# A hybrid decoder layer on one core: expert slots kept per 256 tokens instead of per half of 128

**Profile.** How to read it: one execution, slowest core, us unless ns; L and a number is a source line. 1 busy time by engine, 2 the same in 40 slices (tenths; PEclk the granted TensorE clock), 3 DMA queues, 4 the chain that set the end, 5 groups by cost and what they waited for, 6 DMA issues and landing times.

```text
span 1045.9 us, 17182 instructions
## 1 busy us (share of the span) xinstructions
PE 1001.6 (96%) x7371; PEld 519.8 (50%) x7371; DVE 315.3 (30%) x691; ACT 205.6 (20%) x407; POOL 61.7 (6%) x84
## 2 busy tenths in 40 slices
PE   6999999999999999999999999999999999999998
PEld 5888443579874555444743333333333333333343
DVE  2555802266636334112521111111111111111122
ACT  1200201215330563111301111111111111111111
POOL 5000600000052000000000000000000000000000
PEclk9999999999999999999999999999999999999999
DMA  7633342420022242656459999999999999999911
GB/s 226 236 139 138 125 161 81 161 81 1 1 81 80 81 154 88 232 186 246 190 192 414 421 421 421 421 421 421 421 420 421 420 421 421 421 421 421 421 42 41
DMA packets 60338, 264.41 MB, mean 253 GB/s; under 512 B 5921, under 2 KB 8338, under 8 KB 35346
## 3 DMA queue, kind: packets, MB, share of 16 engines
q1 hardware_dynamic: 58226, 259.77, 62.2%
q10 hardware_dynamic: 2080, 4.19, 1.1%
HBM read 262.91 MB, written 1.05 MB: 252 GB/s over the span
## 4 chain that ended last, share of the span: by engine, by line
PE 62%; DMA 32%; DVE 3%; ACT 1%; issue 1%; SPq 1%; POOL 0%; DVEq 0%; ACTq 0%; POOLq 0%
DMA arena<-in_we_up 31%; PE bank L722 23%; PE bank L1075 12%; PE bank L750 8%; PE bank L807 5%; PE bank L715 3%; PE bank L1117 3%; PE bank L1008 1%; ACT arena L546 1%; PE bank L1028 1%; PE bank L784 1%; PE bank L893 1%; SPq L408 1%; PE bank L874 1%; PE bank L1093 1%
## 5 line engine op out<-in xcount | busy, mean ns | idle before, releaser
L1075 PE MATMUL bank<-arena 128*32 128x512 f32 x2048 | 226.3, 593 | 17.9 <-DMA arena<-in_we_up 16.8
L722 PE MATMUL bank<-arena,actT 128*128 128x512 f32 x384 | 169.3, 596 | 0.0
L1075 PEld LDWEIGHTS bank<-arena 128*32 128x32 f32 x2048 | 69.7, 110 | 173.3 <-issue 154.4
L546 ACT ACTIVATE arena<-bank 128x512 f32<-128x512 f32 (+2 forms) x132 | 70.7, 571 | 247.0 <-PE bank L722 154.7
L722 PEld LDWEIGHTS bank<-arena,actT 128*128 128x128 f32 x384 | 71.4, 190 | 91.1 <-issue 90.3
L1093 PE MATMUL bank<-arena 128*32 128x512 f32 x1024 | 116.5, 595 | 0.0
L722 PE MATMUL bank<-arena 128*128 128x512 f32 x192 | 83.9, 595 | 2.0 <-ACT arena L546 2.0
L750 PE MATMUL bank<-actT,arena 128*128 128x256 f32 x384 | 83.8, 380 | 1.6 <-DVE actT L1156 1.6
L1526 DVE SCALAR_TENSOR_TENSOR arena<-arena,gslot,bank 128x256 f32<-128x256 f32 x32 | 15.4, 481 | 230.2 <-ACT arena L685 230.2
L750 PEld LDWEIGHTS bank<-actT,arena 128*128 128x128 f32 x384 | 72.6, 190 | 11.7 <-issue 2.0
L685 ACT ACTIVATE arena<-bank 128x256 f32<-128x256 f32 x32 | 12.3, 383 | 278.6 <-PE bank L1075 278.6
(11 more groups left out here) (226 smaller groups left out, 709.4 us busy)
## 6 DMA issues: line engine op xcount, KB each, us to landing
arena<-in_we_gate SPq DMA_DIRECT2D x32, 2048.0 KB, 17.4
arena<-in_we_up SPq DMA_DIRECT2D x32, 2048.0 KB, 21.9
arena<-in_we_down SPq DMA_DIRECT2D x32, 2048.0 KB, 20.2
arena<-in_w_in SPq DMA_DIRECT2D x17, 2048.0 KB, 7.6
arena<-in_w_branch_gdn SPq DMA_DIRECT2D x2, 2048.0 KB, 9.2
arena<-in_w_branch_fox SPq DMA_DIRECT2D x2, 2048.0 KB, 8.0
arena<-in_w_out SPq DMA_DIRECT2D x2, 2048.0 KB, 7.8
arena<-in_w_ple_gate ACTq DMA_DIRECT2D x2, 2048.0 KB, 22.3
```

The costliest lines, as they stand in the source:

```text
L546: a.activation(dst, ps(name)[:, 0:cols_used] if len(dst.shape) == 2 else ps(name)[:, 0:cols_used].rearrange("p (a b) -> p a b", a=dst.shap ...
L722: ins = t.matmul(o[:, :], lhs[:, c, n * P:n * P + P], w[:, c, :], start=(c == 0), stop=(c == KC - 1))
L1075: ins = t.matmul(bank[4][i * CAP:i * CAP + CAP, :], xg[:, c, i * CAP:i * CAP + CAP], w, start=(c == 0), stop=(c == KC - 1))
```

**Starting point.**

| | us |
|---|---|
| median of 3 runs | 1047.5 (1047.46 to 1047.64) |
| the profiled execution | 1047.64 |
| its span, first to last instruction | 1045.9 |
| PE busy | 1001.6 (96%) |
| DVE busy | 315.3 (30%) |
| ACT busy | 205.6 (20%) |
| chain that ended last: PE / DMA | 62% / 32% |

**Computes.**

```
scores = sigmoid(t @ w_router)                      # 256 x 64
idx    = top 8 of (scores + router_bias)            # 8 experts per token
gates  = selected scores / their sum * 2.5          # 256 x 64, zero where not chosen
hid_e  = silu(t @ we_gate[e]) * (t @ we_up[e]) * gates[:, e]    # 64 experts, 1024 -> 256
routed = sum over e of hid_e @ we_down[e]                       # 256 -> 1024
```

**Modification.**

`CAP` becomes 64 and an expert's list runs over all 256 tokens. A pair still has 128 slots, now ordered (expert, slot): two blocks of 64. The one-hot matrix has 128 slot columns for each half of the tokens. Everything that indexes slots follows.

```diff
-CAP = 32
+CAP = 64
-        onehot = sb("onehot", [P, NT * 2 * CAP], BF16)
-        own_gate = sb("own_gate", [P, 12])
-        gpart = sb("gpart", [P, 12])
+        onehot = sb("onehot", [P, NT, 2 * CAP], BF16)
...
-        spread = [at(B0 + 7168 + P * i, P) for i in range(2)]
+        spread = [at(B0 + 7168 + 256 * i, 256).rearrange("p (n t) -> p n t", n=NT) for i in range(2)]
...
-            og = own_gate[:, :].rearrange("p (b k) -> p b k", b=4)
-            seq(select(og, ones[:, 0:12].rearrange("p (b k) -> p b k", b=4), ALU.is_ge, 0.0, 0, [[-CAP, 4], [0, 3]], 1))
-            select(og, og, ALU.is_ge, 0.0, CAP - 1, [[CAP, 4], [0, 3]], -1).then_inc(gate_mask, 1)
...
             o = open_bank("rank")
-            t.matmul(o[:, 0:2 * NE], stri[:, :], chosen[:, :, :], start=True, stop=True)
-            close(t.matmul(o[:, 2 * NE:4 * NE], ones[:, :], chosen[:, :, :], start=True, stop=True), "rank")
+            for n in range(NT):
+                lo = n * NE
+                ins = t.matmul(o[:, lo:lo + NE], stri[:, :], chosen[:, n, :], start=True, stop=(n == 0))
+                if n == 1:
+                    ins = t.matmul(o[:, lo:lo + NE], ones[:, :], chosen[:, 0, :], start=False, stop=True)
+            for n in range(NT):
+                ins = t.matmul(o[:, 2 * NE:3 * NE], ones[:, :], chosen[:, n, :], start=(n == 0), stop=(n == 1))
+            close(ins, "rank")
...
                     for c in range(4):
-                        for n in range(NT):
-                            for k in range(3):
-                                ins = t.matmul(bank[5 + half][:, c * P + n * 2 * CAP:c * P + (n + 1) * 2 * CAP], hparts[:, k, n, (4 * half + c) * P:(4 * half + c + 1) * P],
-                                               onehot[:, n * 2 * CAP:(n + 1) * 2 * CAP], start=(k == 0), stop=(k == 2))
+                        for i, (k, n) in enumerate((k, n) for k in range(3) for n in range(NT)):
+                            ins = t.matmul(bank[5 + half][:, c * P:c * P + P], hparts[:, k, n, (4 * half + c) * P:(4 * half + c + 1) * P],
+                                           onehot[:, n, :], start=(i == 0), stop=(i == 5))
...
             def places(e2):
-                t.transpose(bank[7][:, DE:DE + CAP * 2].bitcast(BF16), onehot[:, :], identb[:, :])
-                t.matmul(bank[7][:, 400:412], onehot[:, :], gparts[:, :, e2, :], start=True, stop=True).then_inc(place_filled, 1)
+                b16 = bank[7][:, DE:DE + P].bitcast(BF16)
+                for n in range(NT):
+                    t.transpose(b16[:, n * P:n * P + P], onehot[:, n, :], identb[:, :])
+                for n in range(NT):
+                    ins = t.matmul(bank[7][:, 400:406], onehot[:, n, :], gparts[:, n, e2, :], start=(n == 0), stop=(n == 1))
+                ins.then_inc(place_filled, 1)
 
             def add_to_tokens(s):
-                for j in range(2):
-                    for n in range(NT):
-                        hp = slice(2 * CAP * n, 2 * CAP * n + 2 * CAP)
-                        ins = t.matmul(bank[2 * n + j][:, :], spread[s][hp, :], y[hp, WT * j:WT * j + WT],
+                for n in range(NT):
+                    for j in range(2):
+                        ins = t.matmul(bank[2 * n + j][:, :], spread[s][:, n, :], y[:, WT * j:WT * j + WT],
                                        start=False, stop=False, skip_group_check=True)
...
                         for c in range(KC):
-                            for i in range(2 * NT):
-                                w = gu_in[s][:, :, i % 2, c * DE:c * DE + DE]
-                                ins = t.matmul(bank[4][i * CAP:i * CAP + CAP, :], xg[:, c, i * CAP:i * CAP + CAP], w, start=(c == 0), stop=(c == KC - 1))
+                            for e in range(2):
+                                w = gu_in[s][:, :, e, c * DE:c * DE + DE]
+                                ins = t.matmul(bank[4][e * CAP:e * CAP + CAP, :], xg[:, c, e * CAP:e * CAP + CAP], w, start=(c == 0), stop=(c == KC - 1))
...
                             for c in range(2):
-                                for i in range(2 * NT):
-                                    ins = t.matmul(bank[4 + j][i * CAP:i * CAP + CAP, :], hidT[:, c, i * CAP:i * CAP + CAP],
-                                                   d_in[s][:, i % 2, c * D + WT * j:c * D + WT * j + WT], start=(c == 0), stop=(c == 1))
+                                for e in range(2):
+                                    ins = t.matmul(bank[4 + j][e * CAP:e * CAP + CAP, :], hidT[:, c, e * CAP:e * CAP + CAP],
+                                                   d_in[s][:, e, c * D + WT * j:c * D + WT * j + WT], start=(c == 0), stop=(c == 1))
...
                         dve.wait_ge(place_filled, before + 2)
                         dve.wait_ge(phid_ready, before + 1)
-                        v.tensor_tensor(gpart[:, :], bank[7][:, 400:412], own_gate[:, :], ALU.mult).then_inc(place_half, 1)
-                        v.tensor_copy(spread[1 - s], bank[7][:, DE:DE + CAP * 2].bitcast(BF16)).then_inc(spread_made, 1)
-                        dve.wait_ge(place_half, before + 1)
-                        v.tensor_reduce(gslot[:, :], gpart[:, :], AX.X, ALU.add).then_inc(place_ready, 1)
-                        place_tokens(bass.ds(k * 4 + (2 * s + 4), 2))
+                        v.tensor_copy(spread[1 - s], bank[7][:, DE:DE + P].bitcast(BF16).rearrange("p (n t) -> p n t", n=NT)).then_inc(spread_made, 1)
+                        for e in range(2):
+                            lo = e * CAP
+                            v.tensor_reduce(gslot[lo:lo + CAP, :], bank[7][lo:lo + CAP, 400 + 3 * e:403 + 3 * e], AX.X, ALU.add).then_inc(place_half if e == 0 else place_ready, 1)
+
+                        ahead = bass.ds(k * 4 + (2 * s + 4), 2)
+                        for n in range(NT):
+                            dst = onehot[:, n, :].rearrange("p (e s) -> p e s", e=2)
+                            v.tensor_tensor(dst, bc(iota[:, :], 1, 2), bc(posx[:, n, ahead], 2, CAP), ALU.is_equal).then_inc(onehot_half if n == 0 else onehot_ready, 1)
```

More of the change, by code:

```diff
@@ L284, in program @@
         y_ready = [sem("y0_ready"), sem("y1_ready")]
-        spread_made, place_half, iota_moved, gate_mask = (sem(q) for q in ("spread_made", "place_half", "iota_moved", "gate_mask"))
+        spread_made, place_half, onehot_half, iota_moved = (sem(q) for q in ("spread_made", "place_half", "onehot_half", "iota_moved"))
         added = sem("added")
@@ L427, in _ @@
             sp.wait_ge(passes_ready, 1)
-            np_sp = sp.value_load(passes[0:1, 0:1], min_val=1, max_val=P // CAP)
+            np_sp = sp.value_load(passes[0:1, 0:1], min_val=1, max_val=S // CAP)
             with sp.If(np_sp > 1):
@@ L679, in _ @@
             act.wait_ge(passes_ready, 1)
-            np_act = act.value_load(passes[0:1, 1:2], min_val=PAIRS // 2, max_val=PAIRS // 2 * (P // CAP))
+            np_act = act.value_load(passes[0:1, 1:2], min_val=PAIRS // 2, max_val=PAIRS // 2 * (S // CAP))
             with act.Fori(0, np_act) as k:
@@ L1061, in _ @@
             pe.wait_ge(passes_ready, 1)
-            np_pe = pe.value_load(passes[0:1, 0:1], min_val=1, max_val=P // CAP)
+            np_pe = pe.value_load(passes[0:1, 0:1], min_val=1, max_val=S // CAP)
             with pe.Fori(0, np_pe) as r:
@@ L1100, in _ @@
             for n in range(NT):
-                hp = slice(2 * CAP * n, 2 * CAP * n + 2 * CAP)
                 for j in range(2):
-                    t.matmul(bank[2 * n + j][:, :], spread[1][hp, :], y[hp, WT * j:WT * j + WT],
+                    t.matmul(bank[2 * n + j][:, :], spread[1][:, n, :], y[:, WT * j:WT * j + WT],
                              start=False, stop=True, skip_group_check=True).then_inc(added, 1)
@@ L1470, in _ @@
             seq(v.tensor_scalar(posx[:, :, NE:NX], posx[:, :, 0:LOOKAHEAD], -float(CAP), None, ALU.add))
-            close(v.tensor_reduce(gsum[:, 0, 0:1], ps("rank")[:, 2 * NE:4 * NE], AX.X, ALU.max), "rank")
+            close(v.tensor_reduce(gsum[:, 0, 0:1], ps("rank")[:, 2 * NE:3 * NE], AX.X, ALU.max), "rank")
             wait_drained(dve, "rank")
@@ L1475, in _ @@
             seq(v.tensor_scalar(q, m, float(CAP), 1.0, ALU.is_gt, ALU.add))
-            for k in range(2, P // CAP):
+            for k in range(2, S // CAP):
                 seq(v.scalar_tensor_tensor(out=q, in0=m, scalar=float(CAP * k), in1=q, op0=ALU.is_gt, op1=ALU.add))
@@ L1490, in place_tokens @@
             def place_tokens(e2):
-                dst = onehot[:, :].rearrange("p (n e s) -> p n e s", n=NT, e=2)
-                return v.tensor_tensor(dst, bc(bc(iota[:, :], 1, 2), 1, NT), bc(posx[:, :, e2], 3, CAP), ALU.is_equal).then_inc(onehot_ready, 1)
+                for n in range(NT):
+                    dst = onehot[:, n, :].rearrange("p (e s) -> p e s", e=2)
+                    ins = v.tensor_tensor(dst, bc(iota[:, :], 1, 2), bc(posx[:, n, e2], 2, CAP), ALU.is_equal)
+                    if n == 0:
```

(15 more changed lines are left out.)

**Outcome.** New time over old: 1.0695, so slower.

The changed kernel takes 1120.39 us (median of 4 runs, 1120.25 to 1120.41), the kernel before 1047.48 us beside it: 1.0695 times as long, 95% interval 1.0679 to 1.071, +72.9 us. Forecast were 1121.5 us, 1100 to 1140. The profiled execution has a span of 1118.4 us.

The account below looks back on a forecast made before the run. The weights (14.95 us per pair) bound the kernel before; PE's 14.20 + 1.51 + 1.34 + 0.10 = 17.15 us would take over. From 532.0 us, 32 pairs take 548.8 us, last adds 1081.8, then 38.1: 1121.5 us, range 1100 to 1140.

Parts of the forecast that it names:

- Two paces: Stage of the experts before the change: weights take 14.95 us per pair, PE 14.20, so PE has 0.75 us of slack.
- Gate/up and down at 0: Two tiles of 64 columns run side by side, 16 steps of 0.43 us and 8 for down as now: cost 0.
- tiles of 64 don't overlap: Rival: gate/up and down passes over 512 columns run singly, +10.3 us per pair, 1451 us; chance 0.03.
- Adds, +1.51 us: Adds to the tokens: 8 full-array passes one after another, 3.43 us instead of 1.92, per pair.
- Gather, +1.34 us: Gather: 48 matmuls with 128 moving columns at 57 ns, 2.74 us instead of 1.40, per pair.
- Places +0.10: Places: one transpose more at 0.06 us and one gate product more at 0.04 us or less, per pair.
- DVE hidden: DVE's work per pair grows by some 0.4 us, hidden ahead of the second down product with 2 us to spare.
- The edges: First gather and places ahead of the stage cost +1.44 us, start 532.0 us; behind the stage the last adds cost +0.6 us.
- late next: With the stall for `in_we_up` gone, 5 us to spare, PE itself is what is late next.

Follow-up runs that it names:

- with fewer bytes: The kernel before, with only half of each down matrix loaded, 5.24 MB per pair for 6.29: 1024.58 us, ratio 0.977.
- both costs taken back: The changed kernel with 64 moving columns in each gather matmul and 64 rows in each add to the tokens: 1049.22 us, ratio 1.0007.
- each cost alone in the kernel before: The kernel before, with 128 moving columns in each gather matmul: 1066.0 us; or with all 128 rows in each add of the loop: 1075.99 us.
- The swapped loops: The changed kernel with gate/up's loops swapped, all 8 chunks of the first expert's tile, then all 8 of the second's: 1286.41 us, ratio 1.2271.

**Why the prediction was right.**

**Two paces.** Shown from both sides: with fewer bytes PE's 14.19 us per pair appear and the kernel gets 23 us faster; with both costs taken back the time stops at 1049 us, where the sum of the steps would have had 1028; each cost alone in the kernel before loses only what lies above 14.95 us, 17 of 42 and 27 of 51 us.

**Gate/up and down at 0.** Shown: 7.02 or 6.97 and 3.48 us per pair for 7.00 and 3.46. The row of line 952 carried over from 128 to 512 columns. The swapped loops show that this hangs on the order: with the tiles a loop apart, the rival "tiles of 64 don't overlap" is nearly true.

**Adds, +1.51 us.** 1.61 measured. The step was under-sized in its changeover: of the 0.2 us that went beyond four steps before I took all away, but only the half towards the transposes is gone (they follow at 0.43, no more at 0.53 us); the half between the first and the second pass stands in both kernels. That is 3 us in 32 pairs. The starts of the single passes show it, of the adds before one of each two that run side by side:

```
before  805.587                          gate/up, the last pass
        806.110 806.643 807.072 807.502  adds: 0.52 ahead, then 0.53, 0.43, 0.43
        808.028 808.196 808.305          transposes 0.53 behind, 0.17 apart; gather
after   811.850                          gate/up, the last pass
        812.372 812.906 813.335 813.764  adds: 0.52 ahead, then 0.53, 0.43, 0.43
        ...     815.481                  adds, the last of eight
        815.910 816.019 816.128          transposes 0.43 behind, 0.11 apart; gather
```

A change of shape costs 0.1 us ahead of the first pass of the new shape and 0.1 us behind it, or 0.06 where that pass has 128 columns. With full-array adds the one between adds and transposes is gone, and with it also the 0.05 us by which the transposes now hand over sooner to the gather. The loads are hidden, as the row of line 1117 had it:

```profile
L1056 PEld LDWEIGHTS bank<-arena x256: 186/190/191, 538.4 to 1071.9; 128*128 128x128 f32 x128
```

256 loads of 190 ns would be 48.6 us, and the adds' passes are 0.43 us apart all the same. By the Trainium skill's rule that a weight load overlaps a running matmul only when the row groups differ ("TensorE: Matmul & The Clock Gate", Part 3, what overlaps and what doesn't) they would have been paid; the trace disagrees here too.

**Gather, +1.34 us.** 1.28 measured, 56 ns each for the 57 taken. The single transpose of line 1046 was a good stand-in for 48 matmuls in a row.

**Places +0.10, DVE hidden.** 0.08 measured. DVE's work grew by 0.56 us, more than the 0.4 estimated, and 1.93 us of its cover are left.

**The edges.** The stage began at 531.41 us, not at 532.0: the start moved by 0.85 us for the forecast's 1.44. The gather began 0.17 us sooner. The places are not on the path in the way that the forecast had it, since gate/up waits for DVE's copy of the gather alone, and the idle time ahead of gate/up shrank from 1.10 to 0.76 us. With the gather back at 64 columns it is 1.08 us again, so it goes with the gather; why stays open. The last adds start at 1080.36 us for 1081.8. The timeline behind them, against the earlier trace rows:

```profile
1080.36 3.67 PE L1105 MATMUL bank<-arena 128*128 128x512 f32 x8 [0.84 <-issue]
1083.87 2.04 PE L1112 MATMUL bank<-ident,h 128*128 128x128 f32 x16
```

From the last adds to the end it is 38.0 us, for 38.1.

So the misses are small and partly cancel: in 32 pairs +3 us for the adds, -2 for the gather, -2 for the 0.05 us at the transposes and -1 for places, against which the down product has +1, and -0.6 at the start. That the time came within 1.1 us is in part luck; without the cancelling it would have been some 4 us off, still well inside the range.

**The DMA.** The mean rate between 560 and 1060 us is 368 GB/s, forecast 367. What was said to be late next, nothing but PE, holds. The room was larger than forecast: 27 us less a landing of 21.9 was put at 5, but with the queue no longer full `in_we_up` lands after 13.6 us, and some 13 us are left.

**What to carry to other kernels.**

Where two resources are within some 5% of each other, measure the pace of each where it is alone, and price a change as what the slower one becomes: the same 1.3 us cost 17 us in one kernel and 42 in the other. When work is packed in small tiles, count passes by what they occupy of the array: halving the number of matmuls gained nothing in gate/up, while twice the rows in the adds or twice the moving columns in the gather cost nearly twice the time (1.92 to 3.53 us, 1.40 to 2.68). Before speeding up the busier engine, look whether it waits for a stream, and in that stream for bytes that aren't needed yet: here this gave 6.7 us where the weights were the bound, and nothing where PE was.

**What the runs showed of the hardware.**

- Two tiles of 64 columns were worked side by side all through where their matmuls alternate in the program. With all of one tile's first, only the last four passes of the first tile ran beside the second's: 12.17 us for 6.97.
- A change of tile shape costs about 0.1 us ahead of the first pass of the new shape and up to 0.1 us behind it: 64-row adds between tiles of 32 columns and full-array transposes take four steps and 0.2 us, full-array adds behind tiles of 64 columns eight steps and 0.1 us.
- Bf16 matmuls that change a weight tile of 128 x 128 each time follow one another at 29 ns with 64 moving columns and at 56 ns with 128. The second 64 columns cost 27 ns, nearly as much as the first, which leaves next to nothing for the load in either.
- Full-array float32 weight loads of 190 ns are hidden behind passes that are 0.43 us apart, though all have the same 128 rows.
- Behind 1.26 us of idle time the same product took 8.80 us in one execution and 7.10 in another, with a granted clock of 0.57 and 1.00 in its first part.
